# FFN products of a PSUM bank: wide and narrow matmuls in turn, where eight wide ones were followed by eight narrow ones

## The chip, the cores and the metric

One core of a Trainium2 chip runs the whole program. The metric is the device time of one execution in microseconds (us), as the median of several executions. ns are nanoseconds.

## The reference

A sequence of 256 tokens with 1024 features goes through two blocks of two layers each, all in float32. A layer of the first block is FFN, mixer, FFN; a layer of the second is mixer, FFN. So there are six FFN stages, and each computes

```
swiglu(u) = (silu(u @ w_gate) * (u @ w_up)) @ w_down     # 1024 -> 2816 -> 1024
```

for a normalised u. The mixers (attention of several kinds, pooling, gated linear attention) and their projections lie between the FFN stages.

## The kernel before

Activations lie transposed: features on the 128 partitions, the 256 tokens along the free dimension. Weights stream in parts of up to 1 MB, through a ring of three buffers (`raw`). For each part ScalarE rounds the float32 weights into `w_hi` (line 291) and VectorE subtracts to get the rest `w_lo` (line 298). Activations are split in the same manner: `x_hl[:, c, 0, :]` is the high and `x_hl[:, c, 1, :]` the low half of chunk c of 128 features, and `hid_hl` holds the 22 chunks of the hidden layer. A product is then the sum of three: w_hi by high, w_hi by low, w_lo by high.

In the FFN the weights are the stationary operand. One **wide** matmul streams 512 columns (high and low of a chunk, 2 x 256) against a 128x128 block of `w_hi` and adds to all 512 columns of a PSUM bank. One **narrow** matmul streams the 256 high columns against the block of `w_lo` and adds to columns 0 to 255 of the same bank. A pair of both is one chunk's contribution to one bank. Each matmul has its own weight load before it.

An FFN stage has 22 gate and up parts (`p` = 0 to 21), each with 8 chunks for two banks, then 4 times 3 down parts (8, 8 and 6 chunks of `hid_hl`), again for two banks each. The order on TensorE is that of the program:

- At p = 0 `matmul_pair` is called for chunk after chunk, and for both banks in each chunk, since the chunks of x come one by one (a wait on `xlo_ready` before each). Its wide matmul has line 486 in the profile, its narrow one line 487.
- In all the other parts `matmul_run` handles a bank at a time: all the wide matmuls of its 6 or 8 chunks (line 492), then all the narrow ones (line 494). Before a part TensorE waits for `low_ready` of that part, which is for w_hi and w_lo both, and for a free pair of banks (`up_free`). After the last narrow matmul of a part `part_used` is raised, by which ScalarE may write the ring's slot anew.

In two gate and up parts of a stage, small matmuls for the norm's statistics (lines 508 and 515) stand between the two banks. VectorE and ScalarE empty the banks (lines 1567 to 1578, 1093, 1096) while TensorE works on the next. The mixers' projections use three matmuls of one width per chunk (`matmul3`, lines 480 to 482, and lines 645 to 647), and aren't touched.

Of the kernel before, what the change touches and what calls it, by code (L numbers as in the profile page):

```python
# [18 lines left out]
SEQ, D, DEPTH = 256, 1024, 2  # L19
# [180 lines left out]
def build(nc, w, out):  # L200

    with ExitStack() as ctx:
# [28 lines left out]
        ps = ctx.enter_context(nc.psum_tensor("ps", [P, 8, 512], F32))  # L231
# [252 lines left out]
        def matmul_pair(bank, w_h, w_l, hl, start, stop):  # L484

            nc.tensor.matmul(ps[:, bank, :], w_h, hl.rearrange("p x n -> p (x n)"), start=start, stop=False, skip_group_check=True)  # L486
            return nc.tensor.matmul(ps[:, bank, 0:SEQ], w_l, hl[:, 0, :], start=False, stop=stop, skip_group_check=True)

        def matmul_run(bank, kc, w_h, w_l, hl, start, stop):

            for c in range(kc):
                nc.tensor.matmul(ps[:, bank, :], w_h(c), hl(c).rearrange("p x n -> p (x n)"), start=start and c == 0, stop=False, skip_group_check=True)  # L492
            for c in range(kc):
                m = nc.tensor.matmul(ps[:, bank, 0:SEQ], w_l(c), hl(c)[:, 0, :], start=False, stop=stop and c == kc - 1, skip_group_check=True)  # L494
            return m

        @block.tensor
        def _(pe):
# [20 lines left out]
            def ffn(i0, post_norm):  # L519
# [4 lines left out]
                for p in range(2 * STEPS):  # L524
# [11 lines left out]
                    if p:  # L536
                        order = []
                        for f in range(2):
                            if p == stats_at and f == 1:
                                pe.wait_ge(const_in, 16)  # L540
                                stats_sum(STATS_FFN)
                            if p == stats_at + 1 and f == 1:
                                pe.wait_ge(root_ready, due("root_ready"))
                                to_rows(STATS_FFN, rstd)
                            m = matmul_run(pair_banks(p) + f, KC, lambda c: hi[:, c, f * P:(f + 1) * P], lambda c: lo[:, c, f * P:(f + 1) * P],
                                           lambda c: x_hl[:, c, :, :], True, True)
# [8 lines left out]
                for q in range(KC // 2):  # L555
                    if q == 1:
                        pe.wait_ge(up_free, u0 + 2 * STEPS)
                    for n, (k0, kc) in enumerate(((0, 8), (8, 8), (16, 6))):
                        i = i0 + 2 * STEPS + 3 * q + n
                        part_ready(i)  # L560
                        hi, lo = view(w_hi, i), view(w_lo, i)
                        for c in range(2):
                            if q == 0 and c == 0:
                                pe.wait_ge(hidlo_ready, h0 + (k0 + kc) // 2)
                            m = matmul_run(down_bank(2 * q + c), kc, lambda k: hi[:, k, c * P:(c + 1) * P], lambda k: lo[:, k, c * P:(c + 1) * P],
                                           lambda k: hid_hl[:, k0 + k, :, :], k0 == 0, n == 2)
                            if n == 2 and c == 0:
                                m.then_inc(chunk_done, 1)
                        m.then_inc(part_used, 1)
# [1592 lines left out]
```

## Time and profile before

| what | value |
|---|---|
| median of 3 runs | 1962.49 us (1962.42 to 1963.77) |
| the profiled execution's own time | 1963.77 us |
| its span in the trace | 1961.4 us |
| TensorE busy / weight loads busy | 97% / 84% of the span |
| VectorE / ScalarE / GpSimd busy | 69% / 50% / 8% |
| mean DMA rate | 167 GB/s |
| mean granted TensorE clock | 0.991 of full |

Matmuls are pipelined: the busy time of one reaches over the start of the next, so a matmul's rate is read from the distance between starts, not from its duration.
### The profile page before, as it was taken

To read this page: it belongs to the slowest core of one execution; us is meant where nothing else is said; L and a number is where in the kernel's file an instruction comes from. 1 tells how busy PE (TensorE), PEld (TensorE's weight loads), DVE (VectorE), ACT (ScalarE), POOL (GpSimd) and SP (SyncE) were. 2 spreads that over 40 slices of the span, in tenths; PEclk is the share of its full clock that TensorE was granted. 3 is DMA by queue.
4 is the path that set the end of the run, shared out by engine and by line. 5 is a ranking of instruction groups with operands and counts; after the bars stand their busy time and mean duration, and the time that the engine had idled before them with its cause. 6 is when DMAs were issued, how large, how long until landed. Compare 5 with 4: busy or idle time off the path is not lost.

```text
span 1961.4 us, 26191 instructions
## 1 busy us (share of the span) xinstructions
PE 1911.5 (97%) x10948; PEld 1650.5 (84%) x10948; DVE 1347.7 (69%) x1493; ACT 976.4 (50%) x1228; POOL 153.5 (8%) x157
## 2 busy tenths in 40 slices
PE   8999999999999999999999999989998999989997
PEld 6888878888888888788888888888887888888886
DVE  6876676787677766768876555578865555578864
ACT  5444565544444446555444655445444655445442
POOL 0000422100000005111000200000000200000000
PEclk9999999999999999999999999989999999999999
DMA  7554533355455555324555443445554443445542
GB/s 264 202 186 171 199 118 107 130 196 187 175 199 188 183 182 189 108 105 155 192 183 176 162 163 129 172 151 185 191 177 160 134 169 129 172 151 175 191 177 81
DMA packets 47637, 326.78 MB, mean 167 GB/s; under 512 B 5536, under 2 KB 5536, under 8 KB 12192
## 3 DMA queue, kind: packets, MB, share of 16 engines
q1 hardware_dynamic: 46656, 322.73, 46.2%
q10 hardware_dynamic: 864, 2.39, 0.3%
q8 instruction: 86, 1.41, 0.3%
q14 instruction: 31, 0.25, 0.0%
HBM read 324.05 MB, written 1.05 MB: 166 GB/s over the span
## 4 chain that ended last, share of the span: by engine, by line
PE 84%; issue 9%; DVE 4%; ACT 2%; DMA 1%; POOL 0%; SPq 0%; POOLq 0%; DVEq 0%; ACTq 0%
PE ps L492 31%; PE ps L494 16%; PE ps L480 8%; PE ps L482 8%; PE ps L481 8%; PE ps L690 2%; PE ps L645 1%; PE ps L647 1%; PE ps L646 1%; PE ps L657 1%; PE ps L486 1%; DVE w_lo L298 1%; PE ps L679 1%; PE ps L579 1%; PE ps L662 1%
## 5 line engine op out<-in xcount | busy, mean ns | idle before, releaser
L298 DVE TENSOR_TENSOR w_lo<-raw,w_hi 128x2048 fp32r<-128x2048 f32 (+5 forms) x315 | 700.9, 2227 | 270.0 <-ACT w_hi L291 267.2
L291 ACT CAST w_hi<-raw 128x2048 fp32r<-128x2048 f32 (+5 forms) x315 | 582.2, 1849 | 565.6 <-PE ps L494 380.9
L492 PE MATMUL ps<-x_hl,w_hi 128*128 128x512 f32 x2016 | 506.2, 393 | 5.8 <-DVE w_lo L298 5.8
L492 PEld LDWEIGHTS ps<-x_hl,w_hi 128*128 128x128 f32 x2016 | 362.4, 189 | 71.6 <-DVE w_lo L298 6.5
L494 PEld LDWEIGHTS ps<-x_hl,w_lo 128*128 128x128 f32 x2016 | 275.0, 190 | 19.7
L494 PE MATMUL ps<-x_hl,w_lo 128*128 128x256 f32 x2016 | 281.0, 282 | 0.0
L492 PE MATMUL ps<-hid_hl,w_hi 128*128 128x512 f32 x1056 | 268.9, 394 | 0.0
L480 PE MATMUL ps<-w_hi,x_hl 128*128 128x512 f32 (+3 forms) x672 | 263.3, 392 | 3.8 <-DVE x_hl L1494 3.8
L482 PE MATMUL ps<-w_hi,x_hl 128*128 128x512 f32 (+3 forms) x672 | 255.2, 380 | 0.0
L481 PE MATMUL ps<-w_lo,x_hl 128*128 128x512 f32 (+3 forms) x672 | 254.4, 379 | 0.0
L1567 DVE TENSOR_REDUCE ffn_tmp<-ps 128x512 f32<-128x1024 f32 x132 | 161.4, 1223 | 104.4 <-PE ps L494 103.7
L492 PEld LDWEIGHTS ps<-hid_hl,w_hi 128*128 128x128 f32 x1056 | 188.7, 188 | 33.9
L494 PEld LDWEIGHTS ps<-hid_hl,w_lo 128*128 128x128 f32 x1056 | 145.6, 188 | 13.1
L480 PEld LDWEIGHTS ps<-w_hi,x_hl 128*128 128x128 f32 x672 | 127.1, 189 | 26.7 <-issue 5.4
L494 PE MATMUL ps<-hid_hl,w_lo 128*128 128x256 f32 x1056 | 149.2, 282 | 0.0
L482 PEld LDWEIGHTS ps<-w_hi,x_hl 128*128 128x128 f32 x672 | 126.9, 189 | 23.8
L481 PEld LDWEIGHTS ps<-w_lo,x_hl 128*128 128x128 f32 x672 | 127.3, 189 | 20.3
L2046 POOL TENSOR_TENSOR stat<-stat,const 128x2 f32<-128x2 f32 x14 | 26.9, 1922 | 1467.1 <-DVE stat L1511 823.8
L1061 ACT ACTIVATE x_hl<-h,gains 128x256 fp32r<-128x256 f32 x80 | 38.8, 506 | 97.9 <-DVE h L1628 70.5
L1093 ACT ACTIVATE ffn_tmp<-ffn_tmp 128x512 f32<-128x512 f32 x66 | 41.7, 632 | 89.2 <-DVE ffn_tmp L1573 88.6
L1096 ACT CAST hid_hl<-ffn_tmp 128x512 fp32r<-128x512 f32 x66 | 41.0, 621 | 35.9 <-DVE ffn_tmp L1578 35.1
L1651 DVE TENSOR_REDUCE stat<-ps 128x4 f32<-128x512 f32 (+1 forms) x24 | 23.0, 957 | 40.4 <-PE ps L667 36.6
(253 smaller groups left out, 2010.0 us busy)
## 6 DMA issues: line engine op xcount, KB each, us to landing
raw<-in_parts SPq DMA_DIRECT2D x275, 1024.0 KB, 4.7
raw<-in_parts SPq DMA_DIRECT2D x24, 768.0 KB, 4.2
raw<-in_parts SPq DMA_DIRECT2D x4, 928.0 KB, 4.5
raw<-in_parts SPq DMA_DIRECT2D x4, 864.0 KB, 4.3
raw<-in_parts SPq DMA_DIRECT2D x6, 512.0 KB, 3.7
raw<-in_parts SPq DMA_DIRECT2D x4, 576.0 KB, 3.7
const<-in_const ACTq DMA_DIRECT2D x1, 1098.0 KB, 6.0
h<-in_x_t SPq DMA_DIRECT2D x2, 512.0 KB, 6.2
```

The source lines that it names most:

```text
L291: nc.scalar.copy(w_hi[:, i % RING, 0:n_of(i)], raw[:, i % RING, 0:n_of(i)]).then_inc(high_ready, 1)
L298: nc.vector.tensor_tensor(w_lo[:, s, 0:n], raw[:, s, 0:n], w_hi[:, s, 0:n].bitcast(F32), ALU.subtract).then_inc(low_ready, 1)
L480: nc.tensor.matmul(out_, a_hi, b_hi, start=start, stop=False, skip_group_check=True)
L481: nc.tensor.matmul(out_, a_hi, b_lo, start=False, stop=False, skip_group_check=True)
L482: return nc.tensor.matmul(out_, a_lo, b_hi, start=False, stop=stop, skip_group_check=True)
L492: nc.tensor.matmul(ps[:, bank, :], w_h(c), hl(c).rearrange("p x n -> p (x n)"), start=start and c == 0, stop=False, skip_group_check=True)
L494: m = nc.tensor.matmul(ps[:, bank, 0:SEQ], w_l(c), hl(c)[:, 0, :], start=False, stop=stop and c == kc - 1, skip_group_check=True)
L690: m = nc.tensor.matmul(ps[:, 2, k * 64:(k + 1) * 64], b["pT"][:, kt, k * P:(k + 1) * P], b["v"][k][kt], start=kt == 0, stop=kt == b["qt"], ...
L1061: nc.scalar.activation(x_hi(c), h[:, c, :], ACT.Copy, scale=gains[:, s, c:c + 1]).then_inc(xhi_ready, 1)
L1093: nc.scalar.activation(g_tmp, g_tmp, ACT.Silu).then_inc(silu_ready, 1)
L1096: nc.scalar.copy(hid_hl[:, p - 1:p + 1, 0, :], u_tmp.rearrange("p (f n) -> p f n", f=2)).then_inc(hidhi_ready, 1)
L1567: return nc.vector.tensor_reduce(dst.rearrange("p (f n) -> p f n", f=2), ps[:, b:b + 2, :].rearrange("p b (x n) -> p b n x", x=2), AX_X, A ...
```

## The change

`matmul_run` no longer has two loops. One loop over the chunks calls `matmul_pair`, so that each wide matmul is followed by the narrow one of the same chunk, into the same bank. The number of instructions, their operands and sizes, the waits before a part and the signals after it stay as they are. Both lines of the changed matmuls become those of `matmul_pair`.

```
         def matmul_run(bank, kc, w_h, w_l, hl, start, stop):
 
             for c in range(kc):
-                nc.tensor.matmul(ps[:, bank, :], w_h(c), hl(c).rearrange("p x n -> p (x n)"), start=start and c == 0, stop=False, skip_group_check=True)
-            for c in range(kc):
-                m = nc.tensor.matmul(ps[:, bank, 0:SEQ], w_l(c), hl(c)[:, 0, :], start=False, stop=stop and c == kc - 1, skip_group_check=True)
+                m = matmul_pair(bank, w_h(c), w_l(c), hl(c), start and c == 0, stop and c == kc - 1)
             return m
```

## Rows read from the trace of the kernel before

**Rows 1.** The page: the chain that ended last, by engine, then line.
```profile
PE 84%; issue 9%; DVE 4%; ACT 2%; DMA 1%; POOL 0%; SPq 0%; POOLq 0%; DVEq 0%; ACTq 0%
PE ps L492 31%; PE ps L494 16%; PE ps L480 8%; PE ps L482 8%; PE ps L481 8%; PE ps L690 2%; PE ps L645 1%; PE ps L647 1%; PE ps L646 1%; PE ps L657 1%; PE ps L486 1%; DVE w_lo L298 1%; PE ps L679 1%; PE ps L579 1%; PE ps L662 1%
```

**Rows 2.** Groups of instructions by form, TensorE: busy us, mean ns, idle before.
```profile
L492 PE MATMUL ps<-x_hl,w_hi 128*128 128x512 f32 x2016 | 506.2, 393 | 5.8 <-DVE w_lo L298 5.8
...
L492 PE MATMUL ps<-hid_hl,w_hi 128*128 128x512 f32 x1056 | 268.9, 394 | 0.0
```

**Rows 3.** Busy time by stretch: in gate and up parts, in down parts.
```profile
580.00:620.00 40.00, 40.00 (x231) 35.20 (x231) 32.55 (x25) 18.25 (x15) 0.00 (x0) 1.00 0.56 201
```
```profile
670.84:732.70 61.86, 61.86 (x354) 54.02 (x353) 40.27 (x46) 26.65 (x26) 0.00 (x0) 1.00 0.53 192
```

**Rows 4.** Chain that ended last, in order of time, gate and up.
```profile
600.21 0.95 PE ps L494 x8
601.17 1.84 PE ps L492 x8
603.01 0.95 PE ps L494 x8
```

**Rows 5.** Timeline of TensorE, gate and up: first and last of eight banks.
```profile
601.00 2.00 PE L492 MATMUL ps<-x_hl,w_hi 128*128 128x512 f32 x8
...
620.56 2.00 PE L492 MATMUL ps<-x_hl,w_hi 128*128 128x512 f32 x8
```

**Rows 6.** Timeline of TensorE: one stage's first down matmuls, and what follows its last.
```profile
670.84 2.02 PE L492 MATMUL ps<-hid_hl,w_hi 128*128 128x512 f32 x8
```
```profile
731.99 0.88 PE L494 MATMUL ps<-hid_hl,w_lo 128*128 128x256 f32 x6
732.71 0.40 PE L480 MATMUL ps<-w_hi,x_hl 128*128 128x512 f32 x1
```

**Rows 7.** Timeline of TensorE, p = 0 of the third FFN stage (16 pairs).
```profile
546.91 0.40 PE L486 MATMUL ps<-x_hl,w_hi 128*128 128x512 f32 x1
...
547.62 0.40 PE L486 MATMUL ps<-x_hl,w_hi 128*128 128x512 f32 x1
547.86 0.28 PE L487 MATMUL ps<-x_hl,w_lo 128*128 128x256 f32 x1
547.98 0.40 PE L486 MATMUL ps<-x_hl,w_hi 128*128 128x512 f32 x1
548.21 0.28 PE L487 MATMUL ps<-x_hl,w_lo 128*128 128x256 f32 x1
548.33 0.40 PE L486 MATMUL ps<-x_hl,w_hi 128*128 128x512 f32 x1
...
552.57 2.06 PE L492 MATMUL ps<-x_hl,w_hi 128*128 128x512 f32 x8
```

**Rows 8.** The same in the second and the fourth FFN stage (16 pairs each).
```profile
361.16 0.40 PE L486 MATMUL ps<-x_hl,w_hi 128*128 128x512 f32 x1
...
366.81 1.56 PE L492 MATMUL ps<-x_hl,w_hi 128*128 128x512 f32 x6
```
```profile
891.12 0.40 PE L486 MATMUL ps<-x_hl,w_hi 128*128 128x512 f32 x1
...
896.77 1.11 PE L492 MATMUL ps<-x_hl,w_hi 128*128 128x512 f32 x4
```

**Rows 9.** The same in the fifth FFN stage: its start, and its last 8 pairs.
```profile
1319.06 0.76 PE L486 MATMUL ps<-x_hl,w_hi 128*128 128x512 f32 x1 [3.78 <-DVE x_hl L1494]
...
1324.11 0.40 PE L486 MATMUL ps<-x_hl,w_hi 128*128 128x512 f32 x1
...
1326.89 1.99 PE L492 MATMUL ps<-x_hl,w_hi 128*128 128x512 f32 x8
```

**Rows 10.** The same in the sixth FFN stage: its last 10 pairs.
```profile
1764.43 0.40 PE L486 MATMUL ps<-x_hl,w_hi 128*128 128x512 f32 x1
...
1767.89 1.99 PE L492 MATMUL ps<-x_hl,w_hi 128*128 128x512 f32 x8
```

**Rows 11.** Who waited for line 494 (us, times).
```profile
ACT w_hi L291: 380.9, 150
DVE ffn_tmp L1567: 103.7, 94
```

## The prediction

> **What bounds the kernel now.** I read the page's chain of work that ended last first. TensorE holds 84% of it, and the two lines that the change touches, 492 and 494, hold 31% and 16% [rows 1]: nearly half of the time is the rate at which this one engine gets through these matmuls. The groups by form give their number: 2016 wide ones with `x_hl` in the gate and up parts, 1056 with `hid_hl` in the down parts, and as many narrow ones; before them TensorE stood idle 5.8 us in all [rows 2]. So there are 2016 + 1056 = 3072 pairs of a wide and a narrow matmul. The busy times by stretch show what else could be the bound: TensorE 40.00 of 40.00 us in gate and up parts, where VectorE has 32.55 and ScalarE 18.25, and 61.86 of 61.86 us in the down parts, where VectorE has 40.27 [rows 3]. TensorE never pauses, VectorE has a fifth of the time left, and ScalarE and VectorE wait for line 494, not the other way round [rows 11]. A change of TensorE's rate by one or two per cent therefore goes into the total as it is, up or down; no other engine covers it or caps it.
>
> **What the change does, part by part.** It removes no matmul, no weight load, no wait and no transfer, and adds none. Both halves of a part are released by one wait, so having the first narrow matmul sooner needs nothing earlier. The last instruction of a bank is still a narrow matmul, so banks are handed over, and `part_used` raised, at the same place. Cost of all these: nothing; the reason is that the same instruction carries the same signal. What moves is the order within a bank alone. It costs or gives what the distance between starts of a pair becomes, times 3072.
>
> **The pair now.** In the chain eight wide ones take 1.84 us and eight narrow ones 0.95 us, 2.79 us together [rows 4]. More exactly, from the timeline: seven banks from 601.00 to 620.56 us are 19.56 / 56 pairs = 349.3 ns per pair [rows 5]. The down parts of one stage run from 670.84 to 732.71 us: 61.87 / 176 pairs (4 x 2 x 22) = 351.5 ns [rows 6].
>
> **The pair in turn.** The kernel already holds the new order, at p = 0 of each stage: the same shapes and operands, except that the two banks alternate. It is the nearest row there is. In three stages 16 pairs take 552.57 - 546.91 = 5.66 us [rows 7], 366.81 - 361.16 = 5.65 and 896.77 - 891.12 = 5.65 us [rows 8], that is 353.3 ns per pair, at the full clock and without a gap. In the two last stages the pass begins after an idle time of 3.78 us, with distances of the half clock; once the clock is back, 8 pairs take 1326.89 - 1324.11 = 2.78 us [rows 9] and 10 pairs 1767.89 - 1764.43 = 3.46 us [rows 10], 6.24 / 18 = 346.7 ns. So the same order has two rhythms. In the slow one a wide matmul lasts 0.23 to 0.24 us and a narrow one 0.11 to 0.12 us, in a figure that repeats [rows 7]; in the fast one the pairs are even. The present order lies between both.
>
> The two prices, against the present order:
>
> - Slow rhythm everywhere: (353.3 - 349.3) x 2016 = +8.1 us in gate and up, (353.3 - 351.5) x 1056 = +1.9 us in the down parts, +10.0 us together.
> - Fast rhythm everywhere: (346.7 - 349.3) x 2016 = -5.2 us, (346.7 - 351.5) x 1056 = -5.1 us, -10.3 us together.
>
> No down part runs in turn in this trace, so for `hid_hl` I take the rows of `x_hl`. The down runs are 2.2 ns per pair slower than the others, which could stay on top: +2.3 us more at the slow end.
>
> I choose by where each rhythm was seen. The slow one appears when TensorE comes from full-speed work straight into the pass (and my rows have that three times); the fast one appears only behind a stretch of half clock. Nearly all banks that the change touches follow full-speed work. So for the first four stages I take the slow rhythm, 4/6 of 10.0 = +6.7 us. In the last two the fast one may persist behind the slow clock or be lost at the first interruption; half of each is (3.3 - 3.4) / 2, about nothing. Sum: +6.7 us.
>
> Against its own time the profiled execution would go from 1963.77 to 1970.5 us. It is 1.28 us over the median of 1962.49, so the median becomes 1969.2 us, 0.3% slower.
>
> **A rule that speaks against a difference.** Starts of line 492 in a run of eight lie 1.84 / 8 = 230 ns apart, of line 494 0.95 / 8 = 119 ns [rows 4]. The Trainium skill, "TensorE: Matmul & The Clock Gate", section "Back-to-back issue gap", gives columns / 2.4 + 2.5 ns for a matmul by itself, 216 and 109 ns, and so by estimate 325 ns for a pair in any order. The trace is 24 ns above this, and by the rule the total would stay at 1962.5 us.
>
> **The rivals.**
>
> *Faster: the even rhythm takes hold.* If the pairs of a bank fall into the rhythm of the fifth and sixth stage, the sum is -10.3 us, 1952.2 us. For it: the rows exist, and a bank's pairs follow each other without the waits for single chunks that p = 0 has, and without changing the bank, so that a disturbance may be missing. Against: it was seen only behind the half clock. It decides from the point where gate and up pairs take under 349.3 ns and down pairs under 351.5 ns.
>
> *No effect of the order.* If each matmul's distance depended on its own width alone, wide and narrow would keep their 230 and 119 ns and the total 1962.5 us. For it: both known rhythms lie within 1.3% of the present order on both sides, and a mixture of them over the stages gives the same. Against: rows 7 and 9 show one order at two rates, so that the distances depend on more. The same page, section "What happens when you issue a matmul", says that the next weights are loaded while a matmul streams, and by "LDWEIGHTS" a load takes 128 / 1.2 = 107 ns, an estimate that fits under a narrow matmul of 109. By this the order hides each load as before, again 1962.5 us; no row tells a hidden load from a late one.
>
> *Much slower: every pair costs its dearest step.* The dearest pair of the slow figure runs from 547.62 to 547.98 us, 0.36 us [rows 7]. With one bank in place of two in turn, each pair could be like this: 10.7 x 2016 + 8.5 x 1056 = 30.5 us, 1993.0 us. For it speaks only that two matmuls in a row add to the same columns; but runs of eight into one bank do so already at 230 and 119 ns.
>
> **How the numbers follow.** A measurement of this kernel can tell about 0.2%, 3.9 us, from no change. Slow rhythm in most stages: 0.59. Dearest step: 0.04. Fast rhythm: 0.22. No effect, or a mixture within 3.9 us: 0.15. So slower 0.63, same 0.15, faster 0.22. The range: at the top the slow rhythm everywhere with the down parts' surcharge, 1962.5 + 10.0 + 2.3 = 1974.8, and a little over it, 1976; at the bottom the fast rhythm nearly everywhere, 1953. Outside lie the dearest step and the extreme of the fast case, some 0.15. The likeliest case's own range is 1966.5 to 1975.
>
> **What would show it.** In the changed profile lines 486 and 487 hold all the FFN's matmuls, 3168 of each, with no more than a few us idle before them. The step on the rate is right if a gate and up bank of eight pairs takes 2.82 to 2.83 us from start to start in the first four stages (now 2.79); at 2.77 the fast rival holds. The step on the down parts is right if a stage's 176 pairs take 62.2 us (now 61.87). VectorE's busy time should not move. The prediction would be wrong if the rhythm follows something that I don't see in these rows, such as what stands before a bank, or if idle time appears in front of the banks.

## The result and the profile after

Pairs in turn are a little slower: 1968.42 us median of 11 runs against 1962.42 us of 11 runs of the kernel before, ratio 1.0029 with a 95% interval of 1.0020 to 1.0039, so 6.0 us lost where 6.7 were forecast. What the median hides is the spread. The kernel before ran between 1961.33 and 1963.89 us, the changed one between 1963.39 and 1972.05 us.

The profiled execution took 1969.65 us, with a span of 1967.4 us (6.0 more than before). From its page, the chain that ended last by engine and line, and the groups of the FFN's matmuls (busy us, mean ns, idle before); they answer to [rows 1, 2]:

```profile
PE 85%; issue 9%; DVE 4%; ACT 2%; DMA 1%; POOL 0%; SPq 0%; POOLq 0%; DVEq 0%; ACTq 0%
...
L486 PE MATMUL ps<-x_hl,w_hi 128*128 128x512 f32 x2112 | 751.7, 400 | 13.3 <-DVE x_hl L1492 7.6
...
L486 PE MATMUL ps<-hid_hl,w_hi 128*128 128x512 f32 x1056 | 371.0, 393 | 0.0
```

The same work stands under two other lines, and no new wait came up: the 13.3 us of idle time before line 486 stand against 9.1 and 5.8 us before lines 486 and 492. In the stretch from 580 to 620 us, VectorE is busy as long as before [rows 3], to the hundredth:

```profile
580.00:620.00 40.00, 40.00 (x228) 34.67 (x228) 32.55 (x28) 18.19 (x16) 0.00 (x0) 1.00 0.57 200
```

TensorE gets through 228 matmuls there, and got through 231. So the loss is one of rate. In each of the stages two to six, 24 pairs come first, then the norm's first small matmuls, 16 pairs, its second small matmuls, and after them a long stretch of 312 gate and up pairs with nothing in between. TensorE's timeline of the third stage shows the 16 pairs, the start of the long stretch, its end (the first matmul with `hid_hl`) and the end of the stage's down parts:

```profile
557.83 0.48 PE L486 MATMUL ps<-x_hl,w_hi 128*128 128x512 f32 x1
...
563.47 0.61 PE L513 MATMUL ps<-const,stat 128*128 128x128 f32 x4
563.83 0.48 PE L486 MATMUL ps<-x_hl,w_hi 128*128 128x512 f32 x1
...
674.16 0.39 PE L486 MATMUL ps<-hid_hl,w_hi 128*128 128x512 f32 x1
...
735.95 0.40 PE L480 MATMUL ps<-w_hi,x_hl 128*128 128x512 f32 x1
```

The 312 pairs take 674.16 - 563.83 = 110.33 us. Before, they took 670.84 [rows 6] - 561.81 = 109.03 us; the row of before for that start is

```profile
561.81 0.47 PE L492 MATMUL ps<-x_hl,w_hi 128*128 128x512 f32 x1
```

That is +1.30 us, or 4.2 ns per pair. The 176 down pairs take 735.95 - 674.16 = 61.79 us, 351.1 ns each, where they took 61.87 us [rows 6]: 0.08 us less. The sixth stage of the same profile is another matter:

```profile
1777.63 0.48 PE L486 MATMUL ps<-x_hl,w_hi 128*128 128x512 f32 x1
...
1783.36 0.60 PE L513 MATMUL ps<-const,stat 128*128 128x128 f32 x4
1783.72 0.48 PE L486 MATMUL ps<-x_hl,w_hi 128*128 128x512 f32 x1
...
1784.50 0.39 PE L486 MATMUL ps<-x_hl,w_hi 128*128 128x512 f32 x1
1784.73 0.28 PE L487 MATMUL ps<-x_hl,w_lo 128*128 128x256 f32 x1
1784.85 0.39 PE L486 MATMUL ps<-x_hl,w_hi 128*128 128x512 f32 x1
...
1891.97 0.39 PE L486 MATMUL ps<-hid_hl,w_hi 128*128 128x512 f32 x1
```

Here 312 pairs take 108.25 us, 0.78 us less than before and 2.08 us less than the same code took in the third stage. This is the fast rhythm, 346.7 ns per pair, and it lasts for the whole stretch. Stages two to five are slow in this profile. The 16 pairs before a long stretch have the other rhythm each time: 5.64 us in the third stage (557.83 to 563.47, fast), 5.73 us in the sixth (1777.63 to 1783.36, slow), with the first pair's start-up of 0.08 us in both.

Summed over all FFN stretches, the distances between starts grow by 6.7 us in gate and up and shrink by 0.5 us in the down parts, 6.2 us net, where the span grew by 6.0. About 1.0 us of it isn't the order's: the sixth stage's first 24 pairs begin at the half clock in both profiles, and took 11.08 us at a mean granted clock of 0.74, where they had taken 10.04 us at 0.82.

In the first stage one sees the rhythm switch. From 32.29 us gate and up pairs run fast. A wait of 3.24 us for weights at 38.56 us, with the half clock until 41.46 us, leaves them fast. At 56.52 us TensorE has to wait for weights again, for much less (0.37 us from this narrow matmul's start to the next wide one, in place of 0.12), and the stretch runs slow from there to its end at 141.8 us:

```profile
38.56 0.80 PE L486 MATMUL ps<-x_hl,w_hi 128*128 128x512 f32 x1 [3.24 <-DVE w_lo L298]
...
54.20 0.39 PE L486 MATMUL ps<-x_hl,w_hi 128*128 128x512 f32 x1
54.44 0.28 PE L487 MATMUL ps<-x_hl,w_lo 128*128 128x256 f32 x1
54.55 0.39 PE L486 MATMUL ps<-x_hl,w_hi 128*128 128x512 f32 x1
...
56.52 0.28 PE L487 MATMUL ps<-x_hl,w_lo 128*128 128x256 f32 x1
56.89 0.50 PE L486 MATMUL ps<-x_hl,w_hi 128*128 128x512 f32 x1
```

### The profile page after: what moved, and what is told of

Same layout as the page of the kernel before. It is cut to its first block, busy times and chain, and to the rows that moved or that the text cites. A ratio compares the mean times of both kernels' runs of the same rounds, so it can differ in the third digit from the quotient of the medians.

```text
span 1967.4 us, 26191 instructions
## 1 busy us (share of the span) xinstructions
PE 1919.6 (98%) x10948; PEld 1651.1 (84%) x10948; DVE 1347.8 (69%) x1493; ACT 976.6 (50%) x1228; POOL 153.6 (8%) x157
## 4 chain that ended last, share of the span: by engine, by line
PE 85%; issue 9%; DVE 4%; ACT 2%; DMA 1%; POOL 0%; SPq 0%; POOLq 0%; DVEq 0%; ACTq 0%
PE ps L486 32%; PE ps L487 16%; PE ps L480 8%; PE ps L482 8%; PE ps L481 8%; PE ps L688 2%; PE ps L643 1%; PE ps L645 1%; PE ps L644 1%; PE ps L655 1%; DVE w_lo L298 1%; PE ps L677 1%; PE ps L577 1%; PE ps L660 1%; ACT w_hi L291 1%
## 5 line engine op out<-in xcount | busy, mean ns | idle before, releaser
L486 PE MATMUL ps<-x_hl,w_hi 128*128 128x512 f32 x2112 | 751.7, 400 | 13.3 <-DVE x_hl L1492 7.6
L487 PE MATMUL ps<-x_hl,w_lo 128*128 128x256 f32 x2112 | 595.2, 282 | 0.0
L486 PEld LDWEIGHTS ps<-x_hl,w_hi 128*128 128x128 f32 x2112 | 399.6, 189 | 112.0 <-issue 8.1
L487 PEld LDWEIGHTS ps<-x_hl,w_lo 128*128 128x128 f32 x2112 | 402.0, 190 | 0.0
L486 PE MATMUL ps<-hid_hl,w_hi 128*128 128x512 f32 x1056 | 371.0, 393 | 0.0
L487 PE MATMUL ps<-hid_hl,w_lo 128*128 128x256 f32 x1056 | 298.7, 283 | 0.0
L486 PEld LDWEIGHTS ps<-hid_hl,w_hi 128*128 128x128 f32 x1056 | 198.3, 188 | 45.8
L487 PEld LDWEIGHTS ps<-hid_hl,w_lo 128*128 128x128 f32 x1056 | 198.5, 188 | 0.0
```

## The experiments

All medians stand beside runs of the kernel before on the same chip. In some of these kernels the FFN's matmuls have other lines, as the code above them is longer (495 and 497, or 487 and 488).

**One half of the change at a time.** `matmul_run` gets a block length `step`; the part that is not in turn passes `step=8`.

```diff
+            for c0 in range(0, kc, step):
+                cs = range(c0, min(c0 + step, kc))
+                for c in cs:
+                    nc.tensor.matmul(ps[:, bank, :], w_h(c), ...)       # wide
+                for c in cs:
+                    m = nc.tensor.matmul(ps[:, bank, 0:SEQ], w_l(c), ...)  # narrow
```

Gate and up alone in turn:

> Only the gate and up parts (2016 pairs) are in turn, the down parts are in runs again. Theory: the whole loss lies in gate and up. 176 down pairs of a stage took 61.79 us in turn and 61.87 us in runs, so the total stays at that of the changed kernel, 1962.4 + 6 + 0.4 = 1969 us, and single executions still spread by several us, since the rhythm of a stretch is drawn at its start. Rival, the loss is shared by the down parts as I had it (+1.9 of 10.0 us): 1967 us. Rival, the rhythm is bound to the stage: the same stages are fast in this profile as in the changed kernel's (the sixth from about 1784 us on), and executions agree within 0.1%.

It took 1969.08 us (before 1962.70, ratio 1.0028, 1.0017 to 1.0038), between 1964.17 and 1970.43. In its profile the third and the sixth stage are fast, the second, fourth and fifth slow. The third, which was slow in the profile above:

```profile
564.21 0.48 PE L495 MATMUL ps<-x_hl,w_hi 128*128 128x512 f32 x1
...
672.46 0.39 PE L495 MATMUL ps<-hid_hl,w_hi 128*128 128x512 f32 x1
```

108.25 us for the 312 pairs. The whole loss is in gate and up, and the rhythm isn't bound to the stage. Nor does the fast one need the half clock: in this profile the granted clock was full from 42 us until after 1300 us. The down parts alone in turn:

> Only the down parts (1056 pairs) are in turn. Theory: their rhythm in turn is even with that in runs, 0.4 us less in all: 1962.0 us, and executions agree within 0.15% as before. Rival, down pairs in turn cost 1.8 ns more than in runs: 1964.3 us.

1962.63 us (before 1962.70, ratio 0.9999, 0.9990 to 1.0008), between 1961.57 and 1964.45. Down pairs in turn cost nothing and bring no spread; they took 351.0 ns in all six stages.

**Blocks of two and four.** `step` is 2, then 4, everywhere.

> All parts: two wide, two narrow. Theory of transients: in a run of eight the first five wide matmuls after the narrow ones are slower (up to 236 ns between starts) than the last three (227 ns), and each change from narrow to wide starts this anew; four changes per bank then give nearly the dear rate of the turned order, about 352 ns per gate and up pair, 1968 us. Rival, each order has a rhythm of its own that has nothing to do with the number of changes: anything between 346.7 and 353.3 ns, 1957 to 1971 us; under 349 ns contradicts the transients.

> All parts: four wide, four narrow (the 6-chunk down parts: four, four, two, two). Theory of transients: two changes per bank, between the run of eight (349.3 ns) and the pairs of two, about 350.5 ns, 1965 us. Rival, a rhythm of its own for each order: no monotone row from eight over four and two to one.

Two wide and two narrow took 1958.99 us (before 1962.70, ratio 0.9979, 0.9970 to 0.9988), faster than the kernel before, with executions between 1956.92 and 1959.86. Four took 1966.50 us (ratio 1.0018, 1.0009 to 1.0027). The profile of the order of twos, third stage:

```profile
561.04 0.71 PE L495 MATMUL ps<-x_hl,w_hi 128*128 128x512 f32 x2
561.59 0.40 PE L497 MATMUL ps<-x_hl,w_lo 128*128 128x256 f32 x2
561.83 0.63 PE L495 MATMUL ps<-x_hl,w_hi 128*128 128x512 f32 x2
...
669.81 0.62 PE L495 MATMUL ps<-hid_hl,w_hi 128*128 128x512 f32 x2
...
731.15 0.39 PE L480 MATMUL ps<-w_hi,x_hl 128*128 128x512 f32 x1
```

The 312 pairs take 108.77 us, the 176 down pairs 61.34 us (348.5 ns). With the order of fours the same two stretches took 109.53 and 61.81 us. Counted by block length eight, four, two, one, the 312 pairs take 109.03, 109.53, 108.77, and 110.33 or 108.25 us. That isn't monotone, so the theory falls that each change from narrow to wide matmuls makes the next few slower: the order of twos has four changes per bank and is better than the one with one change.

**Twos in another order.** Every second pair of the changed kernel is turned round, so that the row is wide, narrow, narrow, wide, wide, narrow (the last pair of a bank isn't turned).

```diff
+            order = [(c, x) for c in range(kc) for x in ("wn" if c % 2 == 0 else "nw")]
+            order[-2:] = [(kc - 1, "w"), (kc - 1, "n")]
```

> The changed kernel with every second pair turned round: wide narrow, narrow wide, wide narrow and so on, so that matmuls of one width stand in twos, as in the order of two wide and two narrow. Theory, each order of widths has its own fixed rate: an order of twos runs like the other of twos (348.3 ns in gate and up and in the down parts), 1959 us, with executions close together. Rival, the rate depends on which chunk's operands stand beside each other: the turned order's rate, 353 or 347 ns drawn per stretch, 1968 us with a wide spread.

1962.63 us (before 1963.40, ratio 0.9997, 0.9987 to 1.0006), between 1961.84 and 1964.12. The third stage:

```profile
561.68 0.47 PE L495 MATMUL ps<-x_hl,w_hi 128*128 128x512 f32 x1
...
670.96 0.39 PE L495 MATMUL ps<-hid_hl,w_hi 128*128 128x512 f32 x1
...
732.42 0.39 PE L480 MATMUL ps<-w_hi,x_hl 128*128 128x512 f32 x1
```

Neither theory holds: 312 pairs take 109.28 us, the down pairs 61.46 us. Matmuls of one width in twos aren't enough to get the rate of the order of twos; where a bank begins and ends, or which operands follow each other, counts too. The row of chunks and the ends of the banks were both changed here, so these runs don't tell which of them it is.

**Addresses.** In gate and up the moving operand is `x_hl`, in the down parts `hid_hl`. Distances here are between the starts of the tensors, modulo 4096 bytes: `x_hl` lies where `w_hi` and `w_lo` do, and `hid_hl` 1920 bytes off. Unused tensors move one or the other:

```diff
+        x_hl_pad = sb("x_hl_pad", [P, 480])      # x_hl 1920 bytes on
         x_hl = sb("x_hl", [P, KC, 2, SEQ], F32R)
```
```diff
+        raw_pad = sb("raw_pad", [P, 480])        # all behind the arena 1920 bytes on
         raw = sb("raw", [P, RING, PART])
```

> The changed kernel with x_hl 1920 bytes further on in SBUF, so that it stands to w_hi and w_lo, modulo 4096 bytes, as hid_hl does. Theory of addresses: where the moving operand lies against the stationary one decides the rhythm; gate and up pairs then take the down parts' 351.1 ns (wide 234, 224, 233 ns), without a draw, 1966 us. Rival, the address has no part in it: gate and up stay at 353.2 or 346.8 ns drawn per stretch, 1968 us with a wide spread.

> The changed kernel with everything behind the arena 1920 bytes further on, so that hid_hl stands to w_hi and w_lo, modulo 4096 bytes, as x_hl does; x_hl keeps its distance to them. Theory of addresses: the down pairs take up the rhythms of gate and up, 353.2 or 346.8 ns, in place of 351.1; 1056 of them between +2.2 and -4.5 us. Rival, the address has no part in it: 351.1 ns as before.

Both rates went as the theory of addresses says. With `x_hl` moved, gate and up pairs took the rhythm of the down pairs, 351.0 or 351.1 ns in each long stretch, and no other; the third stage:

```profile
563.24 0.47 PE L487 MATMUL ps<-x_hl,w_hi 128*128 128x512 f32 x1
...
672.85 0.40 PE L487 MATMUL ps<-hid_hl,w_hi 128*128 128x512 f32 x1
...
734.64 0.39 PE L481 MATMUL ps<-w_hi,x_hl 128*128 128x512 f32 x1
```

109.61 us for 312 pairs, 61.79 us for the down pairs. With all behind the arena moved, the down pairs took the two rhythms of gate and up, and each time kept the one that the stretch before them had. First stage (fast before), then third (slow before):

```profile
141.34 0.39 PE L487 MATMUL ps<-hid_hl,w_hi 128*128 128x512 f32 x1
...
202.36 0.39 PE L481 MATMUL ps<-w_hi,x_hl 128*128 128x512 f32 x1
...
673.20 0.40 PE L487 MATMUL ps<-hid_hl,w_hi 128*128 128x512 f32 x1
...
735.38 0.40 PE L481 MATMUL ps<-w_hi,x_hl 128*128 128x512 f32 x1
```

61.02 us (346.7 ns) and 62.18 us (353.3 ns) for 176 pairs. It is the distance that counts and not the address by itself: in this run `x_hl`, `w_hi` and `w_lo` all lie 1920 bytes further on, and gate and up kept its two rhythms (110.32 us in the five long stretches). The totals, 1972.47 us (before 1963.40, ratio 1.0046, 1.0031 to 1.0061) and 1973.81 us (1.0055, 1.0039 to 1.0072), are above those that I expected. With `x_hl` moved, the span without its FFN stretches was 839.3 us, where it was 835.0 us in the changed kernel: the mixers' products read the same buffers, and their 2016 matmuls of `w_hi` or `w_lo` with `x_hl` took 227.9 ns from start to start in place of 225.1, which is more than the 4.3 us. The rates per pair decide here, not the totals.

Two kernels with other distances, 64 bytes (`x_hl`) and 256 bytes (`hid_hl`), then 2048 and 1024 bytes:

> The changed kernel with x_hl 64 bytes and hid_hl 256 bytes off the distance to w_hi and w_lo, modulo 4096 bytes, at which pairs in turn took 353.2 or 346.8 ns. Theory of addresses with a short period: 64 or 256 bytes are whole periods and both keep the two old rhythms. Rival, the period is longer: pairs of one or both take a rhythm of their own (as 351.1 ns at 1920 bytes).

> The same with x_hl 2048 bytes and hid_hl 1024 bytes off. Theory, whole multiples of 1024 bytes are whole periods: both show 353.2 or 346.8 ns. Rival: rhythms of their own. The total also contains what the mixers' projections lose or gain by the moved x_hl (some 4 us lost at 1920 bytes), so the rates per pair decide, not the total.

At 256, 1024 and 2048 bytes no rate but the two old ones came up. The long stretches at 2048 bytes were slow (the first stage's after a fast beginning), and the 16 pairs before each of them were fast. The down parts were slow at 1024 bytes, and at 256 bytes in all stages but the fifth, which took 346.7 ns after a slow stretch. The third stage at 2048 and 1024 bytes:

```profile
564.55 0.48 PE L488 MATMUL ps<-x_hl,w_hi 128*128 128x512 f32 x1
...
674.88 0.40 PE L488 MATMUL ps<-hid_hl,w_hi 128*128 128x512 f32 x1
...
737.06 0.40 PE L482 MATMUL ps<-w_hi,x_hl 128*128 128x512 f32 x1
```

At 64 bytes the long stretches took 353.3 ns as well, but in four stages the 16 pairs before them took 348.7 ns, a value that no other distance gave. 1920 bytes is the only distance with 351.1 ns. So the three whole multiples of 256 bytes behave as no distance, and 64 and 1920 (128 more than a multiple of 256) differ. Each of these distances stands on one profile. The totals, of two runs each, 1975.41 us (before 1963.28, ratio 1.0062, 1.0042 to 1.0082) and 1974.53 us (1.0058, 1.0038 to 1.0078), again contain the mixers.

**Interruptions.** One matmul of a single column, whose result nobody uses, ahead of the first bank of 19 parts in each stage. The trace holds two records for each.

```diff
+                            if p >= 3 and f == 0:
+                                nc.tensor.matmul(ps[:, pair_banks(p) + f, 0:1], ident, ones_col[:, 0:1], start=True, stop=True, ...)
```

> The changed kernel with one more matmul of a single column ahead of the first bank of 19 parts in each FFN stage (114 in all); nothing uses its result. Theory: an interruption draws the rhythm anew, so that the long stretches of 300 pairs at one rate break up and parts at 353 ns stand beside parts at 347 ns in the same stage; the total is that of the changed kernel plus 114 times what one interruption costs (about 0.08 us by the first pair behind the norm's small matmuls, +9 us, 1977 us), and executions come closer together, since many draws are averaged. Rival, the rhythm of a stage is set by something that lasts longer than an interruption: stages stay at one rate from end to end and executions spread as before.

1995.63 us (before 1963.40, ratio 1.0164, 1.0149 to 1.0180), between 1993.80 and 1996.85. An interruption can change the rhythm. In the first stage parts alternated strictly:

```profile
121.92 0.28 PE L544 MATMUL ps<-const 128*128 128x1 f32 x2
122.06 0.48 PE L486 MATMUL ps<-x_hl,w_hi 128*128 128x512 f32 x1
...
127.80 0.28 PE L544 MATMUL ps<-const 128*128 128x1 f32 x2
127.94 0.47 PE L486 MATMUL ps<-x_hl,w_hi 128*128 128x512 f32 x1
...
133.57 0.28 PE L544 MATMUL ps<-const 128*128 128x1 f32 x2
133.71 0.48 PE L486 MATMUL ps<-x_hl,w_hi 128*128 128x512 f32 x1
```

From 122.06 to 127.80 us, 16 pairs take 5.74 us (slow), from 127.94 to 133.57 us 5.63 us (fast), the first pair's start-up in both. The fifth and sixth stage alternated too. But in stages two to four all 19 parts were slow, one after another, as in the second (5.73 us each):

```profile
383.35 0.48 PE L486 MATMUL ps<-x_hl,w_hi 128*128 128x512 f32 x1
...
389.08 0.28 PE L544 MATMUL ps<-const 128*128 128x1 f32 x2
389.22 0.48 PE L486 MATMUL ps<-x_hl,w_hi 128*128 128x512 f32 x1
...
394.95 0.28 PE L544 MATMUL ps<-const 128*128 128x1 f32 x2
```

So "drawn" was the wrong word: equal interruptions at equal distances gave one of two regular sequences, and which one depends on the state in which they find TensorE. That state isn't the rhythm alone, since a slow part was followed by a fast one in three stages and by a slow one in three. I had also mis-sized one interruption: it costs 0.14 us (121.92 to 122.06) and 0.08 us on the first pair, 114 x 0.22 = 25 us of the 27.2 us above the changed kernel, not 9.

**The changed kernel once more.**

> The changed kernel as it is, once more. Theory: which stretches are fast is drawn in each execution, so that this profile shows other stages fast than the first (there the first and the sixth), the down parts 351.1 ns again, and executions between 1963 and 1972 us in steps of about 2 us (312 pairs by 6.5 ns). Rival, fixed by place: the first and sixth stage again.

1968.37 us (before 1963.28, ratio 1.0025, 1.0016 to 1.0035), between 1965.47 and 1970.30. In this profile the fifth and the sixth stage are fast, the second, third and fourth slow. The fifth, which was slow in the first profile (110.33 us) with the same instructions:

```profile
1340.66 0.48 PE L486 MATMUL ps<-x_hl,w_hi 128*128 128x512 f32 x1
...
1448.91 0.39 PE L486 MATMUL ps<-hid_hl,w_hi 128*128 128x512 f32 x1
```

108.25 us. That accounts for the spread: a long stretch takes either 110.33 or 108.25 us. The five of them can move the total by up to 10.4 us from one execution to the next, the first stage's can add to it, and 8.7 us were seen.

The three profiles with this order in gate and up and with the old addresses (this one, the first, and that of gate and up alone) have 15 long stretches in stages two to six. All 15 have the other rhythm than the 16 pairs before them: ten slow after fast, five fast after slow. So a long stretch isn't slow or fast by chance at its start; the norm's second small matmuls switched the rhythm each time. What set the rhythm of the 16 pairs differs from one execution to the next and wasn't traced further.

**Addresses in the old order.** The kernel before, with the second pad.

> The kernel before (eight wide, eight narrow) with everything behind the arena 1920 bytes further on, as in the run in which the down pairs in turn took over gate and up's rhythm. Theory of addresses: the down pairs of the kernel before take 349.3 ns, as its gate and up pairs do, in place of 351.5; a stage's 176 pairs 61.5 us in place of 61.87 us, 2.3 us less in all, and gate and up stay at 349.3. The total then shows what the move costs elsewhere, in the mixers: 1960.3 us if nothing. Rival, the difference of 2.2 ns between down and gate and up comes from something else, as the parts of six chunks: 61.87 us stay.

1962.20 us (before 1962.79, ratio 0.9997, 0.9987 to 1.0006). Its down parts in the third stage:

```profile
670.90 0.40 PE L493 MATMUL ps<-hid_hl,w_hi 128*128 128x512 f32 x1
...
732.39 0.40 PE L481 MATMUL ps<-w_hi,x_hl 128*128 128x512 f32 x1
```

61.49 us, where 61.5 was forecast and 61.87 was the value without the pad [rows 6]; gate and up stayed at 109.03 us. So the difference of 2.2 ns per pair between down and gate and up in the kernel before was one of addresses. The total didn't move by an amount that can be measured: six stages save 2.3 us, and the gate and up stretches of this profile were 2.1 us longer in sum, mostly in the first stage and at the fifth stage's beginning, which wait and run at the half clock for a part of the time.

## Why the prediction was right

*TensorE's rate is the bound and nothing else covers it.* Right but for the first 57 us. The distances between starts grew by 6.2 us in sum (1.0 us of it by a longer half clock) and the span by 6.0 us; no wait appeared. At 56.9 us both kernels wait for the weights of the same part, the one before for 1.3 us and the changed one for 0.25 us, so that the rate of the 112 pairs up to there didn't count.

*What moves is the order alone.* Right: the idle time before the FFN's matmuls didn't grow, and VectorE's busy time in a stretch of 40 us is equal to the hundredth.

*Gate and up pairs in turn, 353.3 ns slow and 346.7 ns fast.* Right in both values. The slow rhythm's term, +4.0 ns a pair, measured +4.2, and the dearest step of the slow figure (0.36 us) never became the rule.

*Down pairs in turn as gate and up pairs, +1.9 us if all are slow, and perhaps 2.3 us more.* Wrong in sign: -0.5 us, at 351.1 ns a pair in all stages. I took the rate of `x_hl` for `hid_hl` for want of a row. The runs with moved tensors show that the pair's rhythm depends on where the moving operand lies against the stationary one, and the down parts had their own, 351.1 ns. The 2.2 ns between the two kinds of runs before, which I had listed as a possible surcharge, had that same cause, but doesn't add to it.

*The slow rhythm follows full-speed work, the fast one the half clock.* Wrong as a rule. Three slow and two fast passes at p = 0 suggested it. In fact several kinds of interruption can switch the rhythm: a short wait for weights, the norm's small matmuls, one matmul of a single column. In the profile of gate and up alone the third stage is fast after more than 500 us at the full clock, and in the two profiles of the changed kernel the fifth stage is once slow and once fast. Where the forecast came true, in stages two to four of both these profiles, the slow rhythm hadn't lasted from p = 0 on: the 16 pairs in between were fast, and the rhythm had been switched twice.

*Four stages slow, two half and half.* Near, by luck: four of the five long stretches behind the first stage were slow in the first profile and three in the second, and the first stage was slow for the most part in both.

*The sum.* +6.7 us against a measured 6.0, also with luck. In it the down parts stand with 4/6 of 1.9, less 0.5 for the last two stages, +0.7 us, and gate and up with +5.9 us. The first profile has -0.5 and +6.7 us, and of the latter 1.0 us is the half clock's. So the down parts were put 1.2 us too high, and the longer half clock, which wasn't forecast, made up for 1.0 of it.

*The rival without effect* fell: the same matmuls in five orders took 349.3, 350.8, 348.3, 350.0, and 353.3 or 346.7 ns a pair. By the formula for a matmul by itself of the Trainium skill's page "TensorE: Matmul & The Clock Gate", section "Back-to-back issue gap", the estimate was 325 ns for a pair, whatever the order. The trace doesn't agree: it gives between 346.7 and 353.3 ns by order, address and history. Nor does it bear out the 107 ns that the prediction took for a weight load: the records of these weight loads last 188 ns each and overlap.

*The fast rival* was right for single long stretches and wrong for most of them.

What stays open is the mechanism. Shown are three dependences: on the order of widths, on the distance of the operands (0, 256, 1024 and 2048 bytes alike, 64 and 1920 not), and on what an interruption leaves behind. What inside TensorE or its reads of SBUF makes them isn't shown; all that was observed are distances between starts.

## What to carry to other kernels

Where TensorE is the bound and all that changes is the order of its matmuls, look for a place in the trace where the new order already runs, and read distances between starts there; but take a rate over only for operands that lie alike in memory. Look at several executions, not one: an order with two stable rhythms shows as a spread, and a profile shows only one outcome of it. If order is free, try short blocks: two wide, two narrow was the best here, 0.21% faster than runs of eight, and steady.

## What I had not expected of the hardware

- The same instructions at the full granted clock take 110.33 or 108.25 us for 312 pairs, and keep to one of these over hundreds of matmuls until something interrupts TensorE. 0.25 us of waiting sufficed once, and 3.24 us didn't in the same stage.
- The norm's second small matmuls before a long stretch switched the rhythm 15 times out of 15.
- 1920 bytes more between two operands moved the rate of a pair from 353.3 or 346.7 ns to 351.1 ns in gate and up, and the other way round in the down parts; in the order of eights, down pairs went from 351.5 to 349.4 ns.
- A matmul of a single column between two banks cost 0.22 us.
